# Borders of the long sequence's MLP: who makes the third x sum, the order of loads and stores, steps kept back for tile ends, and the place of the layer norms

## The chip, the cores and the metric

The kernel runs on one core of one Trainium2 chip. The metric is the time of one execution in microseconds of the device, as the median of several runs. The engines are TensorE (matmuls), VectorE (in the profile DVE), ScalarE (ACT), GpSimd (POOL), and SyncE (SP), which here only issues DMA transfers; ScalarE issues some too. Each of these two has its own DMA queue.

## The reference

One layer of an encoder is applied to a long sequence (1024 rows, `q == 0` in the kernel) and to a short one (512 rows, `q == 1`), with the same weights, all in float32. A recurrent branch and an attention branch are merged, projected and normed; then comes the MLP, on which the change works:

```python
    mix = (jax.nn.sigmoid(gate_lru) * y_lru + jax.nn.sigmoid(gate_attn) * y_attn) @ w_o + b_o
    x = layer_norm(ALPHA * x + mix, ln1_g, ln1_b)

    hu = depthwise_conv(x @ w_up + b_up, w_ffn_conv, b_ffn_conv, FFN_CONV_PAD)
    val, gt = jnp.split(hu, 2, axis=-1)
    ffn = (jax.nn.gelu(gt) * val) @ w_down + b_down
    return layer_norm(ALPHA * x + ffn, ln2_g, ln2_b)
```

D_MODEL is 1024, D_FF is 3072, the convolution has three taps along the positions. The hidden value and the hidden gate have 24 tiles of 128 features each.

## The kernel before, in words

**Precision.** Each float32 operand is split into a rounded head (fp32r) and the rest, its tail; a product is head by head, head by tail and tail by head: three matmuls. ScalarE or VectorE rounds (ACTIVATE Copy, CAST), VectorE or GpSimd subtracts the head from the value.

**Start of the long MLP** (L2837 on VectorE, L2068 on ScalarE, L1094 on on GpSimd). x1, the output of the first layer norm, is turned and split (`split_back`). The first two pairs of hidden tiles (`PLAIN = 2`, a value tile and a gate tile each) are plain products over both chunks of 512 positions. The other 22 pairs (`FAST`) use seven products instead of eight of half-sized blocks, the scheme of Strassen and Winograd. It needs sums of x blocks: T1_sum (L2844, L2845), T2_sum (L2846), T3_sum (made by GpSimd, L1099) and T4, which takes the place of x1b's second half (L2849, L2850). Their heads are made by ScalarE (`round_x`, L2071, L2188), their tails by VectorE (L2852, L2854, L2791) and for T3 by GpSimd (L1111). And it needs, for each pair, the weights A11, A12 and A22 (heads `round_plain_form` on ScalarE, tails `split_plain_forms` on GpSimd) and the sums S1 to S4 of weights (`form_add`, heads `round_sum`, tails `split_sum`).

**A pair on TensorE** (`up_pair`, `form_product`, L1555): A11, then the last product A22 of the pair before, S2, S1, A12, S3, S4, twelve matmuls each. A11 is evicted by ScalarE into l_e (`first_product`) before A12 may add to its bank; the bank of S2 is read by `gate_second` before S3 adds to it, by `value_third` before A22 does; the bank of S1 by `value_second` before S4. Each pair's convolution (a centre on ScalarE, two taps on VectorE, for gate and value), `gelu` and product (`hidden`, semaphore h_ready) run one pair behind. The order of all this work on each engine is written out by hand in `pair_period` of ScalarE and of VectorE. SyncE's `next_pair` stores the three plain weights split (`save_forms`, for the short sequence), loads the next raw weights (`load_pair`) and stores the hidden tile (`store_h`).

**Down.** It goes in 48 steps: 24 hidden tiles for the output tiles 0 to 3 (half 0) and again for 4 to 7 (half 1). For each step SyncE loads a tile of w_down and half a hidden tile, ScalarE rounds both (`round_step`), VectorE splits both (`split_step`, semaphore step_split), into a ring of four; TensorE takes 24 matmuls a step (`whole_step`, L1617) and counts step_used. The raw w_down tiles have two places, so the load of step s waits for the split of step s - 2. In half 0 ScalarE also loads the next x (2 MiB), eight rows of x for the residual (`acc_down`, 512 KiB each) and five broadcast rows; VectorE starts the residual sums. SyncE stores every split w_down once, and loads and stores parts of w_up through GpSimd (`next_rest`).

**Tile ends.** The last `LAST_K = 3` steps of a half are not done step by step but tile by tile, so that the output tiles end one after the other. `last_sum` (VectorE) adds the banks to the residual and frees them (down_added), ScalarE makes squares and root, VectorE scales and shifts, ScalarE stores. The first output tiles of half 1 wait for these banks. The short sequence's first two projections follow the last steps on TensorE.

## Time and profile before

| | us |
|---|---|
| median of 3 runs | 2719.91 (2719.31 to 2720.21) |
| the profiled execution | 2725.42 |
| its span, first to last instruction | 2723.3 |
| TensorE busy | 2615.3 (96%) |
| VectorE busy | 1598.9 (59%) |
| ScalarE busy | 956.7 (35%) |
| GpSimd busy | 585.8 (22%) |

The mean granted clock of TensorE is 0.985 of full speed. The stages that the change touches lie, on the profile's clock, at 1035 to 1105 us (start of the long MLP), 1500 to 1570 (up to down), 1640 to 1690 (half 0 to half 1) and 1780 to 1825 (to the short sequence). In the rows below L12 is line 12 of the kernel, PEclk the granted clock, and what stands in brackets behind a row is how long the engine sat idle before it and whose work ended that.

### The profile page before, as it was taken

What the parts mean: (1) busy time and instruction counts of PE and PEld (TensorE: products, weight loads), DVE (VectorE), ACT (ScalarE), POOL (GpSimd) and SP (SyncE); (2) the same over time, 40 slices, a digit from 0 to 9 for tenths busy, and PEclk for the clock granted to TensorE, in tenths of its full rate; (3) what the DMA queues carried; (4) which work ended last, traced back from release to release, by engine and by line L of the source; (5) the groups of instructions that cost most, each with busy time, mean ns of one, the idle gap of its engine ahead of it and who ended that gap; (6) DMA issues with size and microseconds to landing.
All of it is one profiled execution on the core that took longest, in us unless ns stands there. A gap on an engine that the chain in (4) does not pass through costs nothing.

```text
span 2723.3 us, 32656 instructions
## 1 busy us (share of the span) xinstructions
PE 2615.3 (96%) x11634; PEld 2153.5 (79%) x11634; DVE 1598.9 (59%) x2035; ACT 956.7 (35%) x1344; POOL 585.8 (22%) x308
## 2 busy tenths in 40 slices
PE   8998999999999998999999898999999999999998
PEld 6786888888788876788888686877788778888886
DVE  7799754334513558988888475366742424644445
ACT  3566713213400024444444233338831301211112
POOL 3554542232133614232322022220000000000000
PEclk9998999999999999999999998999999999999999
DMA  6555644544696833445354897976656793545554
GB/s 215 198 193 166 201 174 148 190 146 165 222 359 235 303 137 132 165 159 183 141 184 146 331 342 278 314 249 210 237 196 219 242 353 117 207 187 196 196 196 166
DMA packets 199872, 571.81 MB, mean 210 GB/s; under 512 B 16167, under 2 KB 43047, under 8 KB 197712
## 3 DMA queue, kind: packets, MB, share of 16 engines
q1 hardware_dynamic: 143712, 469.75, 48.3%
q10 hardware_dynamic: 56048, 100.59, 10.4%
q8 instruction: 69, 1.13, 0.2%
q14 instruction: 43, 0.35, 0.0%
HBM read 338.25 MB, written 223.10 MB: 206 GB/s over the span
## 4 chain that ended last, share of the span: by engine, by line
PE 82%; DVE 8%; DMA 4%; ACT 3%; issue 1%; ACTq 1%; SPq 0%; POOL 0%; DVEq 0%; POOLq 0%
PE ps L1163 34%; PE ps L1555 15%; PE ps L1331 8%; PE ps L1617 7%; PE ps L1505 5%; PE ps L1425 4%; PE ps L1213 3%; PE ps L1314 2%; PE ps L1364 2%; DMA gate_in<-gate_dram 1%; DMA W<-w_split 1%; PE ps L1351 1%; PE ps L1216 1%; DVE tau L2395 1%; PE ps L1494 1%
## 5 line engine op out<-in xcount | busy, mean ns | idle before, releaser
L1163 PE MATMUL ps<-XH,W 128*128 128x512 f32 x2752 | 812.8, 393 | 26.2 <-DVE XL L2340 11.9
L1163 PEld LDWEIGHTS ps<-XH,W 128*128 128x128 f32 x2752 | 519.6, 189 | 144.9 <-issue 20.5
L1163 PE MATMUL ps<-XL,W 128*128 128x512 f32 x1376 | 484.1, 392 | 0.0
L1163 PEld LDWEIGHTS ps<-XL,W 128*128 128x128 f32 x1376 | 260.7, 189 | 54.1
L1617 PE MATMUL ps<-Wd,Hd 128*128 128x512 f32 x1152 | 271.0, 398 | 19.7 <-DVE small L2937 10.5
L1617 PEld LDWEIGHTS ps<-Wd,Hd 128*128 128x128 f32 x1152 | 221.1, 193 | 69.5 <-DVE small L2937 12.0
L1331 PE MATMUL ps<-XH,W 128*128 128x512 f32 x672 | 216.4, 393 | 0.0
L1013 POOL TENSOR_SCALAR W<-raw 128x1024 fp32r<-128x1024 f32 (+2 forms) x72 | 91.0, 1264 | 567.0 <-PE ps L1163 302.1
L1014 POOL TENSOR_TENSOR W<-raw,W 128x1024 fp32r<-128x1024 f32 (+2 forms) x72 | 206.4, 2866 | 6.0
L1106 POOL TENSOR_TENSOR A<-raw,A 128x512 fp32r<-128x512 f32 x66 | 128.7, 1950 | 286.6 <-ACT A L2110 280.1
L1555 PE MATMUL ps<-XH,A 128*128 128x512 f32 x528 | 171.5, 392 | 7.3 <-ACT l_e L2134 7.3
L1331 PEld LDWEIGHTS ps<-XH,W 128*128 128x128 f32 x672 | 126.2, 188 | 25.4
L2823 DVE TENSOR_TENSOR Wd<-raw,Wd 128x1024 fp32r<-128x1024 f32 x48 | 61.4, 1278 | 121.4 <-ACT Wd L2210 121.0
L1331 PE MATMUL ps<-XL,W 128*128 128x512 f32 x336 | 131.1, 390 | 0.0
L1555 PEld LDWEIGHTS ps<-XH,A 128*128 128x128 f32 x528 | 100.1, 190 | 28.6 <-ACT l_e L2134 7.7
L1976 ACT ACTIVATE gate_in<-gate_in 128x1024 f32<-128x1024 f32 (+1 forms) x32 | 26.9, 846 | 240.6 <-DMA gate_in<-gate_dram 240.6
L1922 ACT ACTIVATE probs<-probs,small 128x384 f32<-128x384 f32 (+1 forms) x96 | 54.6, 570 | 157.2 <-DVE small L2499 154.2
L1163 PE MATMUL ps<-ATH,W 128*128 128x512 f32 x384 | 108.2, 389 | 0.0
L2210 ACT ACTIVATE Wd<-raw 128x1024 fp32r<-128x1024 f32 x48 | 50.9, 1059 | 158.2 <-DMA raw<-w_down 144.3
L1213 PE MATMUL ps<-u_head,W 128*128 128x512 f32 x240 | 85.6, 411 | 19.6 <-ACT sig L1807 16.3
L1505 PE MATMUL ps<-W,HH 128*128 128x512 f32 x384 | 103.6, 389 | 0.0
L1555 PE MATMUL ps<-XL,A 128*128 128x512 f32 x264 | 103.4, 392 | 0.0
(304 smaller groups left out, 4638.6 us busy)
## 6 DMA issues: line engine op xcount, KB each, us to landing
W<-w_split SPq DMA_DIRECT2D x130, 1024.0 KB, 6.5
w_split<-W SPq DMA_DIRECT2D x59, 1024.0 KB, 6.2
w_split<-A SPq DMA_DIRECT2D x66, 512.0 KB, 3.8
raw<-w_up SPq DMA_DIRECT2D x48, 512.0 KB, 5.7
raw<-w_down SPq DMA_DIRECT2D x48, 512.0 KB, 6.1
w_split<-Wd SPq DMA_DIRECT2D x24, 1024.0 KB, 6.5
raw<-w_qkv_mix SPq DMA_DIRECT2D x28, 512.0 KB, 4.0
h_dram<-l_h SPq DMA_DIRECT2D x24, 512.0 KB, 3.8
```

Source lines behind the costliest of these rows:

```text
L1013: order(pool.tensor_scalar(half(0, slot, 0)[:, 0:width], raw[slot][:, 0:width], 1.0, 1.0, ALU.mult, ALU.mult))
L1014: return pool.tensor_tensor(half(0, slot, 1)[:, 0:width], raw[slot][:, 0:width], half(0, slot, 0)[:, 0:width].bitcast(F32), ALU.subtract)
L1106: pool.tensor_tensor(forms[side][n][:, 1, :], weight_raw(n), forms[side][n][:, 0, :].bitcast(F32), ALU.subtract).then_inc(a_split, 1)
L1163: last = nc.tensor.matmul(bank(group, c), lhs(wl, k), rhs(xl, k, c), start=(k == 0 and n == 0), stop=(k == nk - 1 and n == 2))
L1213: nc.tensor.matmul(ps[:, first + c, :], w[wl][:, m * P:(m + 1) * P], ut[xl][:, c * CH:(c + 1) * CH], start=(i == 0), stop=False)
L1331: last = nc.tensor.matmul(ps[:, 2 + side, :], half(q, slot_of(q, "attn", slab), wl)[:, k * P:(k + 1) * P], x_rhs(xl, k, c), start=(k == 0 ...
L1425: last = nc.tensor.matmul(ps[:, 2 * pair + f, :], X[q][xl][:, k, tt * P:(tt + 1) * P], half(q, slot_of(q, "w_o", k), wl)[:, f * CH:(f + 1) ...
L1505: last = nc.tensor.matmul(ps[:, 2 * pair + f, :], (HH, HL)[xl][:, kk, tt * P:(tt + 1) * P], half(q, DOWN_SLOT[kk], wl)[:, f * CH:(f + 1) * ...
L1555: last = nc.tensor.matmul(ps[:, bank_no, :], forms[side][form][:, wl, k * P:(k + 1) * P], x_form(of, xl)[:, k, :], start=(start and k == 0 ...
L1617: last = nc.tensor.matmul(ps[:, first + f, :], H_down[slot][:, xl, (tt % 4) * P:(tt % 4 + 1) * P], W_down[slot][:, wl, f * CH:(f + 1) * CH ...
L1922: A1(probs[blk % 2][:, hd, 0:(hi - lo) * P], probs[blk % 2][:, hd, 0:(hi - lo) * P], ACT.Exp, bias=stat[:, 4 + hd:5 + hd], accum_out=stat[ ...
L2823: order(V.tensor_tensor(W_down[slot][:, 1, :], raw[k][:, 0:D_MODEL], W_down[slot][:, 0, :].bitcast(F32), ALU.subtract))
```

## The change

- The third x sum (T3_sum) and its tail are made by VectorE, no longer by GpSimd. T3's tail and the tail of T4 stand later in VectorE's order.
- Pair 0: the four weight sums are made before the convolution of tile 0; A22 is rounded third; `FIRST_DONE` is the order of its roundings, `NEXT_ADDED` that of the sums of pair 1. Side 1's S2, S3, S4, S1 and A12 get other places (`FORM_AT`).
- ScalarE and VectorE get an own order for the period of pair 0: l_e is evicted before the weights of pair 1 are waited for; on VectorE it is the new `first_period`.
- SyncE asks for pair 1's raw weights before it stores pair 0's.
- Up to down: `value_first` stands before the gate taps; the store of the last hidden tile stands behind the load of step 4, and the wait for all stores of hidden tiles stands at step 8; the rows of x are loaded one for each of steps 4 to 11 and summed at steps 10 to 17 instead of 8 to 15; the next x is loaded behind the broadcast rows.
- `LAST_K` is 2 instead of 3, for both halves.
- Half 0 to half 1: split 25, then the sums of tiles 1 to 3, then the norms, with splits 26 and 27 before the norms of tiles 2 and 3; on ScalarE all four squares first, then steps 26 to 29 with a store behind each.

```diff
 DONE_ORDER = ("A11", "A12", "S2", "S1", "A22", "S3", "S4")
+NEXT_ADDED = ("S1", "S2", "S3", "S4")
+FIRST_DONE = ("A11", "A12", "A22", "S2", "S1", "S3", "S4")
...
 FORM_AT = ({"A11": "C4", "S2": "C5", "S1": "C6", "A12": "C7", "S3": "F0", "S4": "F1", "A22": "C0"},
-           {"A11": "C1", "S2": "C2", "S1": "C3", "A12": "F2", "S3": "F3", "S4": "F4", "A22": "G"})
+           {"A11": "C1", "S2": "F2", "S1": "F3", "A12": "F4", "S3": "C3", "S4": "C2", "A22": "G"})
...
-LAST_K = 3
+LAST_K = 2
...
-                next_pair(1, 0, up_slab(2, 0))
+                sp.wait_ge(a_split, 3)
+                sp.wait_ge(form_added, 4)
+                load_pair(1 + PLAIN)
+                save_forms(0, 0, up_slab(2, 0))
+                store_h(0)
                 next_pair(2, 1, up_slab(3, 0))
...
-                store_h(FT - 1)
-                sp.wait_ge(h_stored, 16 * FT)
-
...
                 for s in range(RING, FT):
+                    if s == 2 * RING:
+                        sp.wait_ge(h_stored, 16 * FT)
                     next_step(s, s, 0, s % RING)
+                    if s == RING:
+                        store_h(FT - 1)
                     if s % 2 == 0:
                         save_down(s - 2, (s - 2) % RING, down_slab(s - 2))
...
-                    pool.wait_ge(x1_made[q], 2 * KD)
-                    pool.wait_ge(wo_saved, 16 * 6)
-                    pool.tensor_tensor(t_sum[2][:, :, :], x1b[:, half_k:KD, :], x1b[:, 0:half_k, :],
-                                       ALU.subtract).then_inc(t3_made, 1)
...
-                    pool.wait_ge(t_rounded, 3)
-                    pool.tensor_tensor(XT[2][1][:, :, :], t_sum[2][:, :, :], XT[2][0][:, :, :].bitcast(F32),
-                                       ALU.subtract).then_inc(t3_made, 1)
                     split_plain_forms(0, 0)
...
                         wait_plain_forms(0, 0, 0)
                         round_plain_form(0, 0, "A11")
                         round_plain_form(0, 0, "A12")
-                        gelu(0)
+                        round_plain_form(0, 0, "A22")
                         round_sum(0, 0, "S2")
                         round_sum(0, 0, "S1")
-                        round_plain_form(0, 0, "A22")
+                        gelu(0)
                         round_sum(0, 0, "S3")
                         round_sum(0, 0, "S4")
                         plain_pair(1)
+                        gate_centre(1)
+                        value_centre(1)
+                        first_product(0, 0)
 
                         act.wait_ge(t_added, 3)
                         act.wait_ge(slab_done, s0 + 6)
                         A1(x_form("T4", 0), x1b[:, half_k:KD, :], ACT.Copy).then_inc(t_rounded, 1)
-                        pair_period(0, 0)
+                        gelu(1)
+                        wait_plain_forms(1, 1, 0)
+                        round_plain_form(1, 1, "A11")
+                        round_plain_form(1, 1, "A12")
+                        round_sum(1, 1, "S2")
+                        round_sum(1, 1, "S1")
+                        round_plain_form(1, 1, "A22")
+                        round_sum(1, 1, "S3")
+                        round_sum(1, 1, "S4")
+                        gate_half(0, 0)
                         pair_period(1, 1, 1)
...
+                        def load_normed(tt):
+                            if tt >= 4:
+                                act.wait_ge(x_tok_in[tt % 4][0], 16 * (nt // 4 + 1))
+                            act.dma_start(acc_down[:, tt, :], z1_dram[tt, :, :]).then_inc(x_tok_in[tt % 4][0], 16)
+
                         act.wait_ge(form_used, 7 * FAST)
-                        load_x(1)
                         act.wait_ge(t_rounded, 4)
-                        for tt in range(nt):
-                            act.dma_start(acc_down[:, tt, :], z1_dram[tt, :, :]).then_inc(x_tok_in[tt % 4][0], 16)
                         for s in (4, 5):
                             round_step(s)
+                            load_normed(s - 4)
...
+                        load_x(1)
                         for s in range(6, FT + 2):
                             round_step(s)
+                            if s < 4 + nt:
+                                load_normed(s - 4)
                             if 8 <= s < 8 + KD:
                                 head_of_x(1, s - 8)
...
-                        if tt and not (q == 0 and tt == 4):
+                        if tt and not (q == 0 and tt <= 4):
                             store_out(tt - 1)
-                        if q == 0 and tt < 2:
-                            round_step(FT + 2 + tt)
-                        elif q == 0 and tt == 3:
-                            store_out(tt)
-                            for s in range(FT + 4, STEPS):
+                        if q == 0 and tt == 3:
+                            for s in range(FT + 2, FT + 6):
+                                round_step(s)
+                                store_out(s - FT - 2)
+                            for s in range(FT + 6, STEPS):
                                 round_step(s)
...
+                    def first_period():
+
+                        wait_sums(1)
+                        form_add(1, 1, "S1")
+                        form_add(1, 1, "S2")
+                        first = gate_tap(1)
+                        gate_last_tap(1, first)
+                        gate_second(0, 0)
+                        first = value_tap(1)
+                        taps = value_last_tap(1, first)
+                        value_second(0, 0, taps)
+                        dve.wait_ge(t_rounded, 4)
+                        tell(V.tensor_tensor(x_form("T4", 1), x1b[:, half_k:KD, :], x_form("T4", 0).bitcast(F32), ALU.subtract),
+                             t_split, 3)
+                        form_add(1, 1, "S3")
+                        form_add(1, 1, "S4")
+                        split_sum(1, 1, "S2")
+                        split_sum(1, 1, "S1")
+                        hidden(1, taps)
+                        split_sum(1, 1, "S3")
+                        split_sum(1, 1, "S4")
+                        value_third(0, 0)
...
-                        dve.wait_ge(t3_made, 1)
+                        tell(V.tensor_tensor(t_sum[2][:, :, :], second, first, ALU.subtract), t3_made, 1)
...
-                        first = gate_tap(0)
-                        gate_last_tap(0, first)
-                        first = value_tap(0)
-                        taps = value_last_tap(0, first)
                         wait_sums(0)
                         for n in ADDED_ORDER:
                             form_add(0, 0, n)
+                        first = gate_tap(0)
+                        gate_last_tap(0, first)
+                        split_sum(0, 0, "S2")
+                        split_sum(0, 0, "S1")
+                        first = value_tap(0)
+                        taps = value_last_tap(0, first)
+                        dve.wait_ge(t_rounded, 3)
+                        tell(V.tensor_tensor(XT[2][1][:, :, :], t_sum[2][:, :, :], XT[2][0][:, :, :].bitcast(F32), ALU.subtract),
+                             t3_made, 2)
                         hidden(0, taps)
-                        for n in TAIL_ORDER:
-                            split_sum(0, 0, n)
-                        pair_period(0, 0)
+                        split_sum(0, 0, "S3")
+                        split_sum(0, 0, "S4")
+                        first_period()
...
                         gate_third(FAST - 1, 1)
+                        value_first(FAST - 1, 1)
                         first = gate_tap(FT - 1)
                         gate_last_tap(FT - 1, first)
-                        value_first(FAST - 1, 1)
                         first = value_tap(FT - 1)
...
-                                for i in range(4):
-                                    dve.wait_ge(x_tok_in[i][0], 16 * (nt // 2))
-                            if 8 <= s < 8 + nt:
-                                start_long_sum(s - 8)
-                                bias_long_sum(s - 8)
+                            if 10 <= s < 10 + nt:
+                                tt = s - 10
+                                dve.wait_ge(x_tok_in[tt % 4][0], 16 * (nt // 4 + tt // 4 + 1))
+                                start_long_sum(tt)
+                                bias_long_sum(tt)
...
                     last_sum(0)
+                    if q == 0:
+                        split_step(FT + 1)
+                        for tt in range(1, 4):
+                            last_sum(tt)
                     for tt in range(nt):
-                        stat = small[:, sm + 8 * (tt % 2):sm + 8 * (tt % 2) + 8]
+                        stat = last_stat(q, tt)
                         row = out_row(q, tt)
-                        if q == 0 and tt < 3:
-                            split_step(FT + 1 + tt)
-                        if tt + 1 < nt and not (q == 0 and tt == 3):
+                        if q == 0 and tt in (2, 3):
+                            split_step(FT + tt)
+                        if tt + 1 < nt and not (q == 0 and tt < 4):
                             last_sum(tt + 1)
```

## Rows read from the trace of the kernel before

**Rows 1.** The page, part 1: busy time of each engine.
```profile
PE 2615.3 (96%) x11634; PEld 2153.5 (79%) x11634; DVE 1598.9 (59%) x2035; ACT 956.7 (35%) x1344; POOL 585.8 (22%) x308
```

**Rows 2.** Timeline of TensorE, first border: start us, us, line, operation [idle before].
```profile
1041.19 0.80 PE L1494 MATMUL ps<-XH,W 128*128 128x512 f32 x1 [2.36 <-DVE XL L2618]
...
1088.07 0.79 PE L1555 MATMUL ps<-XH,A 128*128 128x512 f32 x1 [7.26 <-ACT l_e L2134]
...
1096.42 0.76 PE L1555 MATMUL ps<-T3H,S 128*128 128x512 f32 x1 [3.33 <-DVE lg_raw L2730]
```

**Rows 3.** Busy time in two stretches: engines, PEclk, DMA share, GB/s.
```profile
1100.00:1500.00 400.00, 399.98 (x1765) 330.97 (x1764) 346.14 (x373) 175.30 (x247) 115.48 (x60) 1.00 0.45 163
...
1570.00:1640.00 70.00, 70.00 (x311) 57.95 (x310) 49.49 (x43) 25.66 (x35) 19.87 (x14) 1.00 0.97 340
```

**Rows 4.** Timeline of VectorE and GpSimd at the x sums.
```profile
1035.00 0.69 DVE L2618 TENSOR_TENSOR XL<-x1b,XH 128x512 fp32r<-128x512 f32 x1
...
1035.72 4.68 DVE L2617 CAST XH<-x1b 128x512 fp32r<-128x512 f32 x1
...
1043.07 2.29 DVE L2844 TENSOR_TENSOR T_sum<-x1b,XH 128x2048 f32<-128x2048 f32 x1
...
1035.03 5.09 POOL L1099 TENSOR_TENSOR T_sum<-x1b 128x2048 f32<-128x2048 f32 x1 [6.28 <-issue]
```

**Rows 5.** Timeline of ScalarE, SyncE and VectorE before pair 1.
```profile
1075.12 1.10 ACT L2079 ACTIVATE lv_raw<-ps,cols 128x1024 f32<-128x1024 f32 x1
...
1078.28 2.48 SPq L818 DMA_DIRECT2D raw<-w_up  x2
...
1086.40 0.69 DVE L2768 TENSOR_TENSOR S_sum<-raw 128x512 f32<-128x512 f32 x1 [5.05 <-DMA raw<-w_up]
```

**Rows 6.** Timeline of VectorE and SyncE in the first steady pairs.
```profile
1104.46 0.68 DVE L2768 TENSOR_TENSOR S_sum<-raw 128x512 f32<-128x512 f32 x1
...
1113.72 0.68 DVE L2730 TENSOR_TENSOR lg_raw<-ps,l_e 128x512 f32<-128x512 f32 x1
...
1131.80 2.16 SPq L848 DMA_DIRECT2D w_split<-A  x3
...
1142.73 0.69 DVE L2768 TENSOR_TENSOR S_sum<-raw 128x512 f32<-128x512 f32 x1 [0.18 <-DMA raw<-w_up]
```

**Rows 7.** Timeline of TensorE, second border.
```profile
1506.14 2.88 PE L1617 MATMUL ps<-Wd,Hd 128*128 128x512 f32 x12
...
1510.92 20.95 PE L1617 MATMUL ps<-Wd,Hd 128*128 128x512 f32 x84 [1.90 <-DVE lv_raw L2722]
...
1537.58 24.57 PE L1617 MATMUL ps<-Wd,Hd 128*128 128x512 f32 x96 [5.70 <-DVE Hd L2825]
...
1563.74 11.58 PE L1617 MATMUL ps<-Wd,Hd 128*128 128x512 f32 x48 [1.59 <-DVE Hd L2825]
```

**Rows 8.** SyncE's timeline, second border, and the transfers from 1541 to 1562.
```profile
1527.58 0.33 SPq L866 DMA_DIRECT2D raw<-w_down  x1
...
DMA packets 2785, 8.50 MB, mean 405 GB/s; under 512 B 265, under 2 KB 265, under 8 KB 2783
```

**Rows 9.** Timeline of TensorE, third border and the end of half 1.
```profile
1654.08 1.65 PE L1617 MATMUL ps<-Wd,Hd 128*128 128x512 f32 x6 [1.24 <-DVE small L2937]
...
1661.59 2.93 PE L1617 MATMUL ps<-Wd,Hd 128*128 128x512 f32 x6 [5.86 <-DVE small L2937]
...
1667.87 2.50 PE L1617 MATMUL ps<-Wd,Hd 128*128 128x512 f32 x5 [3.35 <-DVE small L2937]
...
1796.72 0.39 PE L1163 MATMUL ps<-XH,W 128*128 128x512 f32 x1
```

**Rows 10.** Timeline of VectorE in tile ends, and of TensorE at the last border.
```profile
1660.30 1.22 DVE L2937 CUSTOM_DVE_ANT_0 acc_down<-ps,acc_down 128x1024 f32<-128x1024 f32 x1
...
1790.32 1.28 DVE L2954 SCALAR_TENSOR_TENSOR acc_down<-acc_down,small,l_g 128x1024 f32<-128x1024 f32 x1
...
1816.85 0.77 PE L1213 MATMUL ps<-u_head,W 128*128 128x512 f32 x1 [3.23 <-DMA u_stack<-ur_head]
```

## Prediction of the time after the change

> **What bounds the kernel now.** TensorE. I read the page first: it is busy 96% of the span [rows 1], so only the places where it waits or runs at the lower clock can give time. The timeline of its matmuls shows where, in the stretch that the change touches; the reader is to look at the start times and the idle time in brackets. One matmul of 512 columns follows another after 0.227 us (12 in 2.72 us, a down step of 24 in 5.45 us). Against that pace four borders lose time:
> - Start of the long MLP [rows 2]: the wait of 2.36 us at 1041.19 and slow matmuls behind it cost 4.4 us (48 matmuls of the first tile end at 1049.7 instead of 1045.3; the second tile, 21.8 us, at 1071.46). Pair 0 then needs 72 matmuls, 16.3 us, but its last product ends at 1103.5 (its third-last starts at 1088.07 after 7.26 us of waiting, its second-last at 1096.42 after 3.33): 15.7 us more. Together 20 us.
> - Up to down [rows 7]: step 0 starts at 1506.14, step 8 at 1563.74; eight steps are 43.6 us, so 14.0 us are lost, of which 1.90, 5.70 and 1.59 idle, the rest at the lower clock.
> - Half 0 to half 1 [rows 9]: half 1 starts at 1651.5 (1654.08 less 1.24 idle and a tile of 1.36) and ends at 1796.72, 145.2 us for 130.8: 14.4 us. The waits are 1.24, 5.86 and 3.35; after the second, six matmuls take 2.93 us, twice their time, which is the lower of the clock's two levels (1.2 GHz).
> - MLP to the short sequence [rows 10]: 3.23 us.
> Between them nothing is lost: 400 of 400 us busy at clock 1.00, and 70 of 70 [rows 3].
>
> **The change part by part.** All times are on the clock of the profile before.
>
> *First border.* GpSimd no longer makes the third x sum. It took 5.09 us from 1035.03, and VectorE's cast beside it took 4.68 us where its neighbours take 0.43 [rows 4]. Gone, the split of x1 is done 4.25 us sooner, TensorE doesn't wait at 1041, and pair 0 may start at 1067.1. VectorE's chain starts at 1038.8 and is, before hidden(0) is done: 6 sums and 2 splits of 2048 columns at 2.29 and the moved third split (20.6), four adds and two splits at 0.6 (3.6), four taps at 1.2 to 1.28 (5.0), the product (1.2): 30.4 us, and 2.5, an estimate, for GpSimd's three splits that still run beside it: 1071.8. The moved third sum and split (4.6 us) lie in it. ScalarE then evicts tile 1 (two of 1.10 [rows 5]), makes both centres (2.4) and l_e (0.7): 1076.9. TensorE is done with three products at 1067.1 + 8.2 = 1075.3: it waits 1.6 us where it waited 7.26, because the l_e eviction no longer stands behind the raw weights of pair 1. Those are asked for before the saves, as soon as pair 0's A22 (now rounded third) is split, about 1062 instead of 1078.28 [rows 5], and land before VectorE asks at 1073: its 5.05 us of waiting go. gate_second(0) comes at 1078.4, ahead of the product at 1079.6: the 3.33 us go.
>
> What is late next is in first_period. It puts value_third(0) last, behind T4's split (2.3), the other adds and splits, the product and whatever GpSimd's splits cost: from value_second at 1081.5 that is 2.3 + 1.2 + 1.2 + 1.2 + 1.2 + 0.7 and 1.8 for GpSimd, 1091.1. TensorE, through S3, S4 and A11 at 1087.8, waits 3.3 us. Then comes the raw weights' loop. Pair 1 is rounded behind gelu(1), at 1079.8; the three splits need 6.1 us (from the start of pair 2's in the steady part to its saves at 1131.80) and saves plus loads 10.9 (1131.80 to 1142.73, where VectorE waits 0.18 for the landing) [rows 6]: pair 2's raw weights land at about 1096.8 to 1097.3. gate_second follows 9.9 us behind (1104.46 to 1114.4, [rows 6]), 1107.2, and TensorE wants it at 1102.0: 5.2 us of waiting. It reaches that product at 1107.2, before it did at 1117.1 (1100.74 and six products): 9.9 us gained, less 1.7 for matmuls at the lower clock: **8.2 us**. Bounds: 5 if these two waits grow by 1.5 each, 16 if GpSimd and VectorE disturb each other little and both shrink.
>
> *Second border.* value_first ahead of the gate taps fills 1.36 us in which VectorE idles for the gate centre; it ends by 1507.1, TensorE wants the bank at 1508.9: the 1.90 us go. The load of step 4 now stands ahead of the store of the last hidden tile and not behind its landing: it went out at 1527.58 [rows 8], now at about 1515.7, when split 2 is done. Its split is done by 1523, wanted at 1527.9: the 5.70 us go. But the bytes stay. ScalarE's queue carries 8 rows of x (4.2 MB), the next x (2.1) and five broadcast rows (2.6); before, the first two went while the other queue stood still. Now they are spread over steps 4 to 11 or come at 1530, all beside the loads. By the split of step 11 the two queues must have moved 12.8 MB (eight loads of 0.79, four saves of 1.05, the hidden tile, the rests) and 7.9 MB. At 405 GB/s, what these engines moved with both queues full [rows 8], 20.7 MB are 51.1 us from about 1520.5, and 3 us to round and split: 1574.6, where the pace wants step 11 at 1566.1. So 8.5 us come back as small waits in steps 8 to 11, and about 1.5 at the lower clock: 10.0 lost instead of 14.2, **4.2 us** gained. Bounds: 14 (the step's own loads get more than their share) and -6 (below).
> The Trainium skill (DMA: Bandwidth & Descriptors, Issuing engines are not separate DMA queues) says that transfers of all issuing engines interleave on the same 16 DMA engines; that is how I read these rows, and by it moving transfers between queues wins no bandwidth.
>
> *Third border.* With two steps kept, a tile's end costs 12 matmuls, and step_used of the step before comes four such tiles ahead of the end T: split 25 is ready at T - 6. last_sum (1.22 us and two short ones, 1.45) runs for all four tiles before any norm; before, the third stood behind a norm and split 26 and came at 1660.30 [rows 10]. Sums end at T - 6.7, T - 4, T - 1.2, T + 1.5; the banks are wanted at T, T + 1.4, T + 2.7, T + 4.1: no wait. Behind: two norms (1.28 + 0.16 + 1.28, 2.85 each) to T + 7.1, split 26 to T + 9.0, wanted at T + 10.9; norm and split 27 to T + 13.8, wanted at T + 16.4; split 28, whose load waits for split 26, about T + 18.6, wanted at T + 21.8. Squares come first on ScalarE, so step 26 is rounded at T + 5. **14.2 us** gained; bounds 10 (split 26 late by some us, 1.9 are spare) and 14.4.
>
> *Last border.* The same LAST_K shortens the cover of the tile ends there. VectorE's last seven pieces (from the second sum on: four norms, three sums, 15.7 us) ran from 7.9 us before the end of the down steps; now the second sum can't start before 5.4. The output stores, the next eviction and the gates product hang on it, so 3.23 us of idle time [rows 10] become about 5.9: **-2.7 us**; bounds -2 and -5.
>
> Sum: 8.2 + 4.2 + 14.2 - 2.7 = 23.9 us. The profiled execution took 2725.4 us (2723.3 of span and 2.1 around it), 5.5 above the median of the runs, 2719.9; the waits should be the same in both: 2701.5 profiled, 2719.9 - 23.9 = **2696.0 us** timed.
>
> **The rivals.**
> A. *No new waits*: the borders give 20 + 14 + 14.4 - 2.7 = 45.7, 2674 us. For it: the terms that make my new waits (9.9 us, 6.1 us) are from a stretch in which GpSimd and VectorE slow each other. Against: the bytes at the second border don't go away. Chance 0.08; halfway, at 2685, it is in my range.
> B. *The transfers are slower than I think*: from 1570 to 1640, in a like mix, they moved 340 GB/s while busy 0.97 of the time [rows 3]. At 340, 20.7 MB need 60.9 us, 9.8 more: the second border loses 19.8, gives -5.6, and the sum is 14.1: 2705.8 us. Chance 0.17. The Trainium skill (DMA: Bandwidth & Descriptors, Bandwidth) puts the limit between HBM and SBUF at about 358 GB/s for a core; by it the result would lie near this one. The 405 GB/s of [rows 8] are above it, so the row decides.
> C. *The cast wasn't held up by GpSimd*: the change doesn't do what it says at 1035; 4.3 us less, 2700. For it: only the coincidence of the two rows speaks against it. Chance 0.05, in the range.
> D. *Slower*: the raw weights' loop becomes the bound of the 20 later pairs. VectorE waits 0.18 us for the landing at 1142.73 [rows 6], so the loop is already about as long as TensorE's turn (84 matmuls, 19.07 us). If the new placing of side 1's tiles or the load ahead of the save makes each turn longer than 20.3 us, 20 turns eat the 24 us; at 20.5 the time is 2724. Against: the order inside the steady pairs isn't changed. Chance 0.05.
> E. *The waits only move*: each border keeps its length because the buffers come free as before. Chance 0.05, 2716 to 2724.
>
> **How the numbers follow.** My own case, between 2689 and 2704, has 0.60. The range takes in B, C and the near half of A: 2683 to 2710, leaving out 0.17. A measurement of this kernel can tell about 0.2%, 5.4 us: faster by more than that 0.90, the same 0.05, slower 0.05.
>
> **What would show it.** GpSimd has no 2048-column work near 1035 and the casts of x1 are all near 0.43 us; TensorE runs through 1036 to 1067. Its waits in pair 0 are one of 1 to 2 us for l_e, then one for value_third and one before S3 of pair 1, 3 to 5 us each. In steps 4 to 7 no wait over 2 us, waits behind DMA between steps 7 and 11. No wait for last_sum between the halves. The wait for u_stack longer by 2 to 3 us. I am wrong if a wait over 5 us stays at the third border, if steps 12 to 23 wait, or if the up pairs take more than 19.1 us each.

## The result, and the profile after

The changed kernel takes 2704.45 us (median; 2703.37 to 2705.90), the kernel before 2720.06 beside it: a ratio of 0.9939 (95% interval 0.9923 to 0.9954), 15.6 us faster. Forecast were 2696.0 (2683 to 2710) and "faster" with 0.90. Sign and range hold; the centre is 8.4 us off. The profiled executions differ by more, 2725.42 against 2705.36, 20.1 us, and there the sum of 23.9 is 3.8 off. So by these two profiles a little under half of the 8.4 us lies in the stages and the rest in how the profiled execution stands to the median; more executions, below, divide it otherwise.

The page of the changed kernel, part 1 (for [rows 1]):
```profile
PE 2609.1 (97%) x11634; PEld 2151.4 (80%) x11634; DVE 1598.4 (59%) x2037; ACT 956.6 (35%) x1344; POOL 574.4 (21%) x306
```
Its waits of TensorE from 1020 to 1820 us: engine, line, what it waited for, us in total, times, the longest. TensorE's lines have moved by 13 (L1568 a product of a pair, L1630 a down step, L1226 the gates of the short sequence):
```profile
PE ps L1630 <- DVE Hd L2871: 7.3, 2, 4.7
PE ps L1226 <- DMA u_stack<-ur_head: 6.8, 1, 6.8
PE ps L1568 <- issue: 3.9, 1, 3.9
PE ps L1568 <- DVE lg_raw L2760: 3.5, 1, 3.5
PE ps L1568 <- ACT l_e L2147: 2.6, 1, 2.6
```
The same view of the kernel before:
```profile
PE ps L1617 <- DVE small L2937: 10.5, 3, 5.9
PE ps L1617 <- DVE Hd L2825: 7.3, 2, 5.7
PE ps L1555 <- ACT l_e L2134: 7.3, 1, 7.3
PE ps L1555 <- DVE lg_raw L2730: 3.3, 1, 3.3
PE ps L1213 <- DMA u_stack<-ur_head: 3.2, 1, 3.2
PE ps L1494 <- DVE XL L2618: 2.4, 1, 2.4
PE ps L1617 <- DVE lv_raw L2722: 1.9, 1, 1.9
PE ps L1555 <- DVE S L2782: 0.7, 1, 0.7
```
Read what is gone: the 10.5 us for the last sums (third border), the 2.4 for the x split, the 1.9 for value_first. Read what stays: the wait for Hd is 7.3 us before and after, the one for l_e shrank from 7.3 to 2.6 but 3.9 stand beside it now (the row with "issue", the wait for value_third), and the one for u_stack doubled.

TensorE's timeline of the changed kernel at the four borders (as [rows 2, 7, 9, 10]):
```profile
1077.83 0.50 PE L1568 MATMUL ps<-XH,A 128*128 128x512 f32 x1 [2.63 <-ACT l_e L2147]
...
1092.90 0.57 PE L1568 MATMUL ps<-XH,A 128*128 128x512 f32 x1 [3.89 <-issue]
1109.12 0.47 PE L1568 MATMUL ps<-T3H,S 128*128 128x512 f32 x1 [3.46 <-DVE lg_raw L2760]
...
1499.80 32.80 PE L1630 MATMUL ps<-Wd,Hd 128*128 128x512 f32 x144
1537.26 23.47 PE L1630 MATMUL ps<-Wd,Hd 128*128 128x512 f32 x96 [4.67 <-DVE Hd L2871]
1563.41 1.88 PE L1630 MATMUL ps<-Wd,Hd 128*128 128x512 f32 x5 [2.68 <-DVE Hd L2871]
...
1771.88 0.39 PE L1176 MATMUL ps<-XH,W 128*128 128x512 f32 x1
...
1795.62 0.77 PE L1226 MATMUL ps<-u_head,W 128*128 128x512 f32 x1 [6.84 <-DMA u_stack<-ur_head]
```
Between 1563.41 and 1771.88 no wait stands at all. The stages of every kernel below are compared by the same marks of this timeline: A, first matmul of the long MLP to the first down step (1499.80 - 1019.56); B, the down steps (to 1771.88); C, from there to the matmul behind u_stack; D, the rest of the span. In us:

| | A | B | C | D |
|---|---|---|---|---|
| before, two profiles | 486.2, 487.5 | 290.6, 289.0 | 20.1, 19.3 | 906.5, 906.9 |
| changed, two profiles | 480.2, 480.3 | 272.1, 271.3 | 23.7, 23.7 | 907.7, 908.9 |

### The profile page after: what moved, and what is told of

The parts are those of the page before. It is cut to its first block, busy times and chain, and to the rows that moved or that the text cites. A ratio compares the mean times of both kernels' runs of the same rounds, so it can differ in the third digit from the quotient of the medians.

```text
span 2703.3 us, 32662 instructions
## 1 busy us (share of the span) xinstructions
PE 2609.1 (97%) x11634; PEld 2151.4 (80%) x11634; DVE 1598.4 (59%) x2037; ACT 956.6 (35%) x1344; POOL 574.4 (21%) x306
## 3 DMA queue, kind: packets, MB, share of 16 engines
q10 hardware_dynamic: 56048, 100.59, 10.5%
## 4 chain that ended last, share of the span: by engine, by line
PE 83%; DVE 8%; DMA 4%; ACT 3%; issue 1%; ACTq 1%; SPq 0%; POOL 0%; DVEq 0%; POOLq 0%
PE ps L1176 34%; PE ps L1568 14%; PE ps L1344 9%; PE ps L1630 8%; PE ps L1518 5%; PE ps L1438 4%; PE ps L1226 3%; PE ps L1327 2%; PE ps L1377 2%; DMA gate_in<-gate_dram 1%; DMA raw<-w_down 1%; PE ps L1364 1%; PE ps L1229 1%; DMA W<-w_split 1%; DVE tau L2425 1%
## 5 line engine op out<-in xcount | busy, mean ns | idle before, releaser
L1630 PE MATMUL ps<-Wd,Hd 128*128 128x512 f32 x1152 | 264.9, 392 | 7.3 <-DVE Hd L2871 7.3
L1630 PEld LDWEIGHTS ps<-Wd,Hd 128*128 128x128 f32 x1152 | 218.2, 190 | 53.9 <-DVE Hd L2871 8.2
L1568 PE MATMUL ps<-XH,A 128*128 128x512 f32 x528 | 171.4, 392 | 6.5 <-issue 3.9
L1568 PEld LDWEIGHTS ps<-XH,A 128*128 128x128 f32 x528 | 100.0, 189 | 28.3 <-issue 4.3
L1226 PE MATMUL ps<-u_head,W 128*128 128x512 f32 x240 | 85.9, 413 | 23.7 <-ACT sig L1820 16.8
L1568 PE MATMUL ps<-XL,A 128*128 128x512 f32 x264 | 103.4, 392 | 0.0
```

What stands on the lines that cost most here:

```text
L1226: nc.tensor.matmul(ps[:, first + c, :], w[wl][:, m * P:(m + 1) * P], ut[xl][:, c * CH:(c + 1) * CH], start=(i == 0), stop=False)
L1568: last = nc.tensor.matmul(ps[:, bank_no, :], forms[side][form][:, wl, k * P:(k + 1) * P], x_form(of, xl)[:, k, :], start=(start and k == 0 ...
L1630: last = nc.tensor.matmul(ps[:, first + f, :], H_down[slot][:, xl, (tt % 4) * P:(tt % 4 + 1) * P], W_down[slot][:, wl, f * CH:(f + 1) * CH ...
```

## The experiments

**How far one profile stands for all.** The kernel before, unchanged:


> The kernel before once more. On record its profiled execution took 2725.4 us, 5.5 above the median of its runs, while the changed kernel's took 2705.4, 0.9 above its median. If that is scatter of single executions, this profile lies within 3 us of the median of its runs, and the 4.5 us are found in places that the change does not touch. If it belongs to the kernel (some wait of it that is longer under the profiler), it is again 4 to 6 us above.


Profile 2725.04, median of 10 executions 2723.09. That is 2 us apart, so the 5.5 on record was scatter, and more of the median than of the profile: over its 53 executions in this study the kernel before goes from 2713.8 to 2727.5, with a median of 2722.8, and the three shown at first lay 3 us below that. The changed kernel, unchanged:


> The changed kernel once more, to see how far one profile of it stands for all. Before it, three profiles of unchanged second borders (the kernel before twice, and with the tile ends alone) differ by 1.6 us there, and the stretch behind u_stack by up to 4.7 between kernels that are equal in it (902.96 to 907.68 us, the changed kernel's profile the longest). If that is scatter, this profile has 904 to 907 there, and the borders as on record to 1 us: first matmul of the long MLP to down step 0 480.2 to 480.9, down 271.5 to 273, last border 23.5 to 23.9; the median of the runs lies within 1.5 us of 2704.45. If it belongs to the changed kernel, 907 to 908 again.


2705.45 us (2701.71 to 2707.28) against 2724.25 on that chip, ratio 0.9927 (0.9914 to 0.9941): 18.8 us. A, B and C came as expected (B 0.2 us under its bound), D not: 908.9, again the longest, so a little over 1 us of D may belong to the changed kernel. What runs in D is code that the change doesn't touch, and its differences lie mostly in one wait for z_kept in the short sequence (2.9 and 2.6 us before, 4.5 and 4.6 changed). But kernels below with the changed kernel's borders show 2.7 to 4.5 there and D from 904.4 to 906.8. This stays open.

**The x sum alone**, given back to GpSimd in the changed kernel (its tail goes back too; the diff shows the sum):
```diff
-                        tell(V.tensor_tensor(t_sum[2][:, :, :], second, first, ALU.subtract), t3_made, 1)
+                        dve.wait_ge(t3_made, 1)
...
+                    pool.tensor_tensor(t_sum[2][:, :, :], x1b[:, half_k:KD, :], x1b[:, 0:half_k, :],
+                                       ALU.subtract).then_inc(t3_made, 1)
```


> The changed kernel with the third x sum and its tail on GpSimd again, all else as changed. My theory: the cast of x1 beside it takes 4.7 us instead of 0.43, TensorE waits 2.4 us near 1041 and pair 0 starts 4.4 us later; GpSimd's splits of pair 0 come up to 4.6 us later too; VectorE is rid of 4.6 us, so that the waits for l_e, value_third and S3 of pair 1 shrink by at most that: 0 to 4 us slower than the changed kernel, with the loss at 1041 in the trace. Rival C: the cast is long without GpSimd beside it, or short with it: no wait at 1041, and 1 to 4 us faster than the changed kernel, because VectorE has less to do.


2708.39 us; A is 484.2. VectorE's and GpSimd's timelines of this kernel:
```profile
1035.30 0.43 DVE L2655 CAST XH<-x1b 128x512 fp32r<-128x512 f32 x1
1035.76 0.69 DVE L2656 TENSOR_TENSOR XL<-x1b,XH 128x512 fp32r<-128x512 f32 x1
1036.49 4.68 DVE L2655 CAST XH<-x1b 128x512 fp32r<-128x512 f32 x1
1041.21 0.69 DVE L2656 TENSOR_TENSOR XL<-x1b,XH 128x512 fp32r<-128x512 f32 x1
...
1035.79 5.10 POOL L1120 TENSOR_TENSOR T_sum<-x1b 128x2048 f32<-128x2048 f32 x1 [6.28 <-issue]
```
The cast isn't slowed in proportion: it begins behind GpSimd's start and ends at 1041.17, 0.28 us behind GpSimd's end at 1040.89. In the changed kernel, without GpSimd, the cast in that place takes 0.43. Rival C falls. The price is 4.0 us of A; the predicted 4.3 were right. The two waits in pair 0 shrank to 1.77 and 2.25 us, but S3 of pair 1 came 93.6 us behind the first matmul of the long MLP and not 89.6, so nothing of the price was taken back.
The Trainium skill (SBUF — State Buffer, SBUF: two separate sides) says that the port pair which VectorE and GpSimd share is an exclusive lock held for the whole instruction, and that the loser blocks fully. These rows agree: the cast ended 0.28 us behind the GpSimd operation.

**Value_third earlier, and pair 2's weights earlier** (first border):
```diff
                         form_add(1, 1, "S4")
+                        value_third(0, 0)
                         split_sum(1, 1, "S2")
...
-                        value_third(0, 0)
```


> The changed kernel with value_third of pair 0 ahead of the splits of pair 1's sums instead of last in the first period. It comes some 5 us sooner, so the wait of 3.89 us before the last product of pair 0 goes. My theory, the loop of the raw weights sets the pace there (raw weights of pair 2 land at 1098.38, TensorE's next wait ends at 1109.12): that next wait grows by what the first loses, to 6 to 7 us, and the time is within 1 us of the changed kernel's. Rival, VectorE's order sets the pace: 3 to 4 us faster, the later wait stays at 3.5.


```diff
-                next_pair(2, 1, up_slab(3, 0))
+                sp.wait_ge(a_split, 6)
+                sp.wait_ge(form_added, 8)
+                load_pair(2 + PLAIN)
+                save_forms(1, 1, up_slab(3, 0))
+                store_h(1)
```


> The changed kernel with pair 2's raw weights asked for ahead of the save of pair 1's split weights, as the change does it for pair 1. They are asked for 2.1 us sooner and don't share the DMA engines with the 1.5 MB of the save: they land 2 to 5 us before 1098.4. My theory (the loop of the raw weights): the 3.46 us before S3 of pair 1 shrink by as much, 2 to 3.5 us faster. Rival, VectorE's order: the landing comes sooner but value_third and gate_second do not, under 1 us.


The first: 2704.21 us, A 480.9, no gain, as expected. The second: 2701.34 us, A 475.8, 4.5 less where 2 to 3.5 were expected. TensorE's timelines, value_third first, then the early load:
```profile
1101.07 0.50 PE L1568 MATMUL ps<-XH,A 128*128 128x512 f32 x1 [1.90 <-ACT l_e L2147]
1109.99 0.77 PE L1568 MATMUL ps<-T3H,S 128*128 128x512 f32 x1 [5.89 <-DVE lg_raw L2760]
```
```profile
1092.17 0.47 PE L1572 MATMUL ps<-XH,A 128*128 128x512 f32 x1 [2.26 <-issue]
1104.52 0.47 PE L1572 MATMUL ps<-T3H,S 128*128 128x512 f32 x1 [1.18 <-DVE lg_raw L2764]
1108.29 0.47 PE L1572 MATMUL ps<-XH,S 128*128 128x512 f32 x1 [0.79 <-DVE lv_raw L2771]
```
With value_third early the 3.89 us go, and come back as 1.90 and as 5.89 instead of 3.46: S3 of pair 1 starts 90.0 us behind the first matmul of the long MLP, in the changed kernel 89.6. With the early load it starts at 85.7, though only SyncE's order was changed. So the raw weights' loop sets the pace here. VectorE's rows show the landing, for the changed kernel and for this one:
```profile
1098.38 0.69 DVE L2798 TENSOR_TENSOR S_sum<-raw 128x512 f32<-128x512 f32 x1 [4.85 <-DMA raw<-w_up]
```
```profile
1093.77 0.69 DVE L2802 TENSOR_TENSOR S_sum<-raw 128x512 f32<-128x512 f32 x1 [0.97 <-DMA raw<-w_up]
```
Both edits in one:


> Both earlier changes in one: value_third of pair 0 ahead of the splits, and pair 2's raw weights asked for ahead of the save. Alone the first gave nothing (the wait moved to S3 of pair 1), the second 4.7 us in the trace. My theory of two rivals for the same stretch: now that the raw weights come sooner, the wait of 2.3 to 3.9 us before the last product of pair 0 is worth something: 1 to 3 us faster than with the early load alone, 2698 to 2700. Rival, the wait moves again to S3 or S4 of pair 1: within 1 us of the early load alone, 2701.


2700.71 us, A 476.4, against 2701.34 and 475.8 with the early load alone: the rival holds, my expectation falls. S3 of pair 1 waits 3.84 us again, at the same distance of 85.8. What is left is VectorE's own order: 9.9 us from pair 2's first sum to gate_second (1095.07 to 1104.97), and only 1.19 us of idle time ahead of that sum. What the other edits of this border give (the early load of pair 1's weights, the own order of pair 0's period) was not run one by one; that l_e no longer waits for the raw weights is read from the rows alone.

**The next x later** (second border), loaded in four parts behind steps 12 to 15:
```diff
-                        load_x(1)
                         for s in range(6, FT + 2):
                             round_step(s)
...
+                            if 12 <= s < 16:
+                                load_x(1, s - 12, s - 11)
-                            if 8 <= s < 8 + KD:
-                                head_of_x(1, s - 8)
+                            if 15 <= s < 15 + KD:
+                                head_of_x(1, s - 15)
```


> The changed kernel with the next x loaded in four parts, one behind the rounding of each of steps 12 to 15, instead of all behind the broadcast rows; its heads are made from step 15 on. Theory of the bytes: 2.1 MB less, 5.2 us at 405 GB/s, have to pass before step 11's split: about 5 us gained, the rest of the waits at steps 6 to 11. Rival, ScalarE held while it issues: it stood 7.46 us in the issue of these four transfers and rounded step 6 only then; without them the 4.67 us before step 6 go and nothing comes back at steps 10 and 11: 8 to 10 us gained, none of it in the wait for the raw weights. Against both: the steps from 12 on begin to wait, no gain.


2700.53 us; B is 269.2, 2.5 less than the changed kernel's two profiles. What it was to tell apart stands in ScalarE's timeline of the changed kernel:
```profile
1526.52 7.46 ACTq L1717 DMA_DIRECT2D x_in<-xT  x4
1534.10 1.06 ACT L2234 ACTIVATE Wd<-raw 128x1024 fp32r<-128x1024 f32 x1 [9.88 <-issue]
1534.15 3.44 ACTq L2249 DMA_DIRECT2D acc_down<-z_dram  x1
```
ScalarE stands 7.46 us in the issue of four transfers (in the kernel with the next x later each of them takes 0.37 to 0.39), and rounds step 6 only then. Taken away, this wait goes, but in its place this one stands on TensorE:
```profile
1547.83 27.39 PE L1630 MATMUL ps<-Wd,Hd 128*128 128x512 f32 x108 [3.99 <-DVE Hd L2872]
```
two steps later, behind a load that SyncE asked for at 1531.23 and that ScalarE got 13.4 us later:
```profile
1544.66 1.06 ACT L2234 ACTIVATE Wd<-raw 128x1024 fp32r<-128x1024 f32 x1 [7.43 <-DMA raw<-w_down]
```
So ScalarE's issue isn't the whole cause: with it gone, 3.99 us of waiting stand two steps later where 7.35 stood in two places. The theory of the bytes has the direction, but expected twice the gain; the rival, 8 to 10 us with no new wait, falls.

**All of ScalarE's transfers spread**, one of 0.52 MB a step from step 4 to step 20, sums and heads moved to match:
```diff
+                            if s < 9:
+                                dst, name = ((l_g1, "ln1_g"), (l_b1, "ln1_b"), (l_down, "b_down"))[s - 6]
+                                act.dma_start(dst[:, :], A[name].partition_broadcast(P)).then_inc(rows_in[0], 16)
+                            elif s < 15:
+                                load_normed(s - 7)
+                            elif s < 19:
+                                load_x(1, s - 15, s - 14)
+                            elif s < 21:
...
```


> The changed kernel with the 8.9 MB of ScalarE's queue at the second border as one transfer of 0.52 MB behind the rounding of each of steps 4 to 20: rows of x at 4, 5 and 9 to 14, three broadcast rows at 6 to 8, the next x at 15 to 18, the last two rows at 19 and 20; sums and heads later to match. Theory of the bytes: 1.7 MB a step of the loop's own and 0.52 are 2.2 MB in 5.45 us, 408 GB/s, about what the engines moved with both queues full: no wait of more than 2 us at steps 6 to 11, 3 to 5 us faster than with the next x alone moved (which was 2.9 us faster in the stretch than the changed kernel), so 2696 to 2698; some waits under 1 us in steps 12 to 20 may stay. Rival: the waits stay, because the loads are late by their place in the queue behind saves, not by the bytes of the other queue: as the next x alone, 2700 to 2701.


2695.90 us (ratio 0.9904, 0.9887 to 0.9920); B is 265.3, 6.4 less than the changed kernel's two. That is the expectation of the bytes (2696 to 2698), and no wait at all stands before step 22; the rival, the waits stay, falls. Busy time by stretch (columns as [rows 3]; last PEclk, DMA share, GB/s), the changed kernel and then this one:
```profile
1520.00:1545.00 25.00, 20.34 (x84) 16.42 (x83) 8.28 (x8) 5.79 (x7) 4.35 (x4) 0.93 1.03 397
1545.00:1580.00 35.00, 32.32 (x136) 26.25 (x135) 20.67 (x19) 11.99 (x17) 7.39 (x6) 0.95 1.04 412
1580.00:1630.00 50.00, 50.00 (x223) 41.39 (x222) 36.11 (x31) 18.66 (x24) 14.63 (x11) 1.00 0.98 354
```
```profile
1520.00:1545.00 25.00, 25.00 (x112) 20.67 (x112) 8.44 (x8) 6.47 (x8) 5.29 (x4) 1.00 1.03 405
1545.00:1580.00 35.00, 35.00 (x156) 29.00 (x155) 23.91 (x20) 11.06 (x14) 9.70 (x7) 1.00 1.03 415
1580.00:1630.00 50.00, 49.23 (x218) 40.44 (x217) 36.19 (x33) 18.75 (x26) 15.38 (x12) 1.00 1.02 394
```
Up to 1580 the DMA engines are busy throughout in both kernels and move about the same, 397 and 412 GB/s against 405 and 415; what differs is what they move first. TensorE is busy 60 of 60 us instead of 52.7. The rest of the bytes goes through from 1580 on, where the changed kernel moved 354 GB/s and this one 394. The busy share of the engines did not show that room: it was 0.98 there already. From 1620 on, waits of 0.77, 1.57 (for a last sum, between the halves) and 0.77 us come back.

**The second border alone undone**, and **the tile ends alone** in the kernel before:


> The changed kernel with the second border as before: last hidden tile stored ahead of step 4's load, the next x and all rows of x asked for at once, value_first behind the gate taps. By the profiles the second border gave 4 us: this kernel is 4 us slower than the changed one, with waits of 1.9, 5 to 8 and 0 to 2 us there. The executions of the kernel before scatter over 12 us, those of the changed one over 2.5; if the scatter sits in this border, it comes back here. Rival, the border gives nothing, since the waits only move: no difference, and the scatter sits elsewhere.

> The kernel before with the changes of the tile ends alone: two steps kept, the sums of tiles 1 to 3 ahead of the norms, splits 26 and 27 before the norms of tiles 2 and 3, ScalarE's squares first. My theory, that this border's gain doesn't hang on the others: 14.4 us gained between the halves, 2.7 to 4.2 lost at the last border, so 10.2 to 11.7 us faster than the kernel before; no wait for the last sums between the halves. Rival, a step of half 1 waits instead because its loads now meet other transfers: 5 us or less, with a wait for Hd at steps 26 to 28.


Without the second border's change: 2706.14 us; B is 274.1, of which both halves at full pace (48 steps of 5.45 us) are 261.6, so 12.5 us are lost, against 10.5 and 9.7 in the changed kernel. By these profiles the second border's change is worth 2.4 us, not 4. The size isn't sharp: seven profiles of this study with both borders as changed have a B of 271.3 to 273.4, which leaves 0.6 to 2.8, and the medians (2706.14 against 2704.45 and 2705.45) can't resolve it.

The tile ends alone: 2713.00 us against 2721.79 (ratio 0.9968, 0.9955 to 0.9980), 8.8 faster and so 1.4 short of the expectation, within the interval. B is 273.9, 15.1 to 16.7 less (the second border's own scatter is in it), and within 0.2 of the other kernel with the old second border. C is 23.6, 3.5 to 4.4 more, D 903.0, 3.7 less for no reason found. The three waits between the halves are gone, and no wait for Hd stands at steps 26 to 28. What two kept steps and what the new order give, each alone, was not run.

The scatter of the kernel before was not found: four executions of the one kernel span 3.6 us, six of the other 4.2. But the kernel before itself spans 5.4 to 6.5 in three series of nine or ten, 7.9 and 12.5 in one of seven and one of thirteen, and the changed kernel's nine span 5.6. So few can't tell where it sits, nor whether it is larger in the kernel before at all.

**The shorter cover at the end**, undone for half 1:
```diff
-                            for kk in range(FT - RING, FT - LAST_K):
+                            for kk in range(FT - RING, FT - LAST_K - side):
...
-                                for kk in range(FT - LAST_K, FT):
+                                for kk in range(FT - LAST_K - side, FT):
```


> The changed kernel with three steps kept for the tile ends of half 1 again, and two for those of half 0. My theory, that the shorter cover of the last tile ends costs 2.7 to 3.6 us: 2.7 to 3.6 us faster than the changed kernel (18.3 to 19.2 below the kernel before), TensorE's wait for u_stack back from 6.84 to about 3.2 us, the second sum 2.7 us further ahead of the end of the down steps. Rival, the short sequence waits for its own transfers whatever the tile ends do: no gain, wait at 6 to 7 us.


2701.83 us, C 19.5 instead of 23.7, TensorE's wait
```profile
1792.99 0.47 PE L1226 MATMUL ps<-u_head,W 128*128 128x512 f32 x1 [2.61 <-DMA u_stack<-ur_head]
```
That is the expectation, and a little more (C was to give 2.7 to 3.6); the rival, no gain, falls. So two kept steps go with the gain between the halves and cost 4.2 us at the end; the two want different values.

**All together**:


> All together: the early load and value_third at the first border, the transfers spread at the second, two steps kept for the tile ends of half 0 and three for those of half 1. If the borders are independent of each other, the gains on the changed kernel's 2704.5 add: 3 to 6 at the first, 6 to 8 at the second, 3 to 4 at the last: 2688 to 2692. If one border's gain is taken back behind it (transfers that collide with the earlier steps, the short sequence waiting for its own loads), 2693 to 2697.


2684.31 us (2683.86 to 2685.36), ratio 0.9861 (0.9845 to 0.9878): 36.8 us below the kernel before, about twice the change's gain. The borders add: A 475.6, B 265.6, C 19.7, each as alone, 14.7 us less than in the changed kernel. It came out 3.7 us below the expectation. D is 902.8, the shortest of all, 5.5 less than the changed kernel's two, and no edit touches that stage: this part of the gain isn't explained.

## Why the prediction was right or wrong

"Put" stands for what the prediction had.

- *The x sum* (4.25 us sooner): right. Pair 0 starts at 1066.88, put at 1067.1; the casts take 0.43; the cost put back gives 4.0.
- *Waits in pair 0 and 1*: all three are where they were put, 2.63, 3.89 and 3.46 us for 1.6, 3.3 and 5.2. The last is shorter though it ends later, at 1109.12 (put: 1107.2), because TensorE came there at 1105.66 and not at 1102.0. hidden(0) is done at 1072.6 (put at 1071.8).
- *First border, 8.2*: A gives 6.0 and, over both pairs of profiles, 6.6. The term that was too small is the raw weights' loop. GpSimd's splits of pair 1 ran from 1081.19 for 6.91 us (put: behind 1079.8, 6.1), the weights landed at 1098.38 (put: 1096.8 to 1097.3), and gate_second came 9.9 us behind, as put. The 1.7 put for the lower clock came too: S3 of pair 1, twelve matmuls, took 4.34 us for 2.72 (mean granted clock 0.72 from 1109 to 1115). That this loop and not VectorE's order sets the pace was argued there and is shown by the two runs.
- *Second border, 4.2*: measured about 2.4. Right: the 1.90 us and the 5.70 go, and the bytes come back as waits. Lost are 10.1 us (put: 10.0; at rival B's 340 GB/s it would have been 19.8), and from 1520 to 1580 the engines moved 397 and 412 GB/s, near the 405 put. Wrong: where they come back. "In steps 4 to 7 no wait over 2 us" failed: put for steps 8 to 11, the waits stood at step 6 (4.67) and step 10 (2.68), the first where ScalarE was held in issuing; no step of mine counted the issues of its own queue as time of ScalarE. That the total fits although the steps don't is in part luck, since the same count of bytes expected twice the gain of the next x moved later. And the base was one profile, which lost 14.6 us here (the prediction says once 14.0 and once 14.2); another of the same kernel lost 12.7. With that base the difference to the changed kernel is 2 to 3 us.
- *Third border, 14.2*: right, no wait is left. But closer than put: split 26 was to be done 1.9 us early. VectorE's timeline has the last sum of tile 3 and the split, GpSimd's what ran beside two of the norm operations:
```profile
1641.63 1.23 DVE L2987 CUSTOM_DVE_ANT_0 acc_down<-ps,acc_down 128x1024 f32<-128x1024 f32 x1 [0.52 <-PE ps L1630]
...
1644.61 1.67 DVE L3011 SCALAR_TENSOR_TENSOR l_b<-l_b,small,l_b 128x1024 f32<-128x1024 f32 x1
1646.32 2.20 DVE L3008 SCALAR_TENSOR_TENSOR acc_down<-acc_down,small,l_g 128x1024 f32<-128x1024 f32 x1
...
1650.07 1.23 DVE L2869 TENSOR_TENSOR Wd<-raw,Wd 128x1024 fp32r<-128x1024 f32 x1
1651.33 0.69 DVE L2871 TENSOR_TENSOR Hd<-Hd 128x512 fp32r<-128x512 f32 x1
...
1645.29 2.14 POOL L1143 TENSOR_TENSOR rest<-rest_raw,rest 128x512 fp32r<-128x512 f32 x1
```
  Half 0 ends at T = 1771.88 - 130.8 = 1641.1; the split is done at 1652.0, T + 10.9, which is when it is wanted. Two norm operations of 1.28 us took 1.67 and 2.20, those beside which GpSimd split a part of w_up; these 1.3 us are most of the 1.9 that were to be spare. In seven of the kernels above TensorE waits 0.69 to 1.41 us for this split.
- *Last border, -2.7*: C gives -3.6 and -4.5, -4.0 in the mean. The second sum came 5.1 us before the end (put: 5.4). From there the working stopped at the norms; behind them ScalarE evicts the first projection only when the last output store has landed, 12.9 us behind the end of the steps (10.6 before), and the way from there to the gates product took 1.3 us more:
```profile
1784.79 0.78 ACT L1765 ACTIVATE ur<-ps,small,cols 128x512 f32<-128x512 f32 x1 [6.42 <-DMA y<-raw]
```
- *Rivals*: A (no new waits), D (longer pairs: from S3 of pair 1 to the first down step it takes 390.7 us, 389.0 before, of which 1.6 are S3 itself at the lower clock) and E (waits only move) did not happen. B's 2705.8 us is nearer to the measured time than my 2696.0, but by chance: the 9.8 us that it takes off the second border were not lost there. The two runs with value_third earlier show E's mechanism at work inside the first border.
- *From the sum to the time*: by the means of two profiles each, A, B and C give 6.6 + 18.1 - 4.0 = 20.7 and D takes 1.6 back: 19.1, where 23.9 was put. The missing 4.8 are 1.6 in A, 0.3 in B, 1.3 in C and 1.6 in D, which the prediction held to be untouched. The 0.3 hides a second border worth 1.8 less than put: the old one lost 13.6 us in the mean of the two profiles of the kernel before, and 12.4 in the mean of the two kernels that kept it. The other weak step is the base: the sum was taken from the median of three executions, 3 us under the median of 53. So of the 8.4 us about 4.8 are in the stages, 2.9 in the base, and the small rest is within the scatter. From 2722.8 the sum gives 2698.9, against 2705.4, the median of the changed kernel's nine.

## What to carry to other kernels

Find out at each border which loop sets the pace before you take a wait away: a wait removed off that loop comes back at the next product, and the cheapest edit of this study that gained (a load ahead of a save, 4.5 us of A) touched neither the engine that waited nor the one it waited for. Where DMA engines are full, order transfers by when they are needed, one for each step, and not by when their buffers come free: here that took 6.4 us off at about the same GB/s. And take the base of a forecast of under 1% from more than three executions.

## What the runs showed of the hardware

- An engine that issues DMAs can be held in the issue: ScalarE stood 7.46 us in that of four transfers, behind six others issued in the 3.2 us before, and 3.44 us in the next one. Asked for one for each step, the same loads took 0.33 to 0.43 us each. That full queues are the reason is my reading; no run varied their fill alone.
- With both queues at work, from 1520 to 1580 us, the 16 DMA engines moved 397 to 415 GB/s of mixed loads and stores in the two kernels shown. From 1580 to 1630 it was 354 and 394 at a busy share of 0.98 and 1.02, so a share near 1 doesn't say that no more can be moved.
  The Trainium skill (Perfetto Trace Analysis, Roofline) puts the ceiling of one core's 16 engines at about 435 GB/s while its neighbour is idle; the rows agree, and its 358 GB/s, which the prediction weighed, is the share where both are active.
- A VectorE cast next to a GpSimd operation of 5.10 us lasts until that one ends (4.68 us for 0.43).
